# Table stage of a PEER layer: the second one-hot matrix made on ScalarE, and a ring of eight

### What does this kernel compute?

```python
# SEQ = 1024 tokens, D = 1024, N_KEYS = 128, N_EXPERTS = 16384, PEER_HEADS = 8, TOPK = 16
def peer_ffn(h, w_q, sub_keys, expert_u, expert_v):
    B, S, D = h.shape
    T = B * S
    hf = h.reshape(T, D)
    q = (hf @ w_q).reshape(T, PEER_HEADS, 2, D_HALF)
    s = jnp.einsum('thid,hind->thin', q, sub_keys)
    sv, si = lax.top_k(s, TOPK)
    cand = (sv[:, :, 0, :, None] + sv[:, :, 1, None, :]).reshape(T, PEER_HEADS, TOPK * TOPK)
    cidx = (si[:, :, 0, :, None] * N_KEYS + si[:, :, 1, None, :]).reshape(T, PEER_HEADS, TOPK * TOPK)
    top_s, pos = lax.top_k(cand, TOPK)
    eidx = jnp.take_along_axis(cidx, pos, axis=-1)
    gates = jax.nn.softmax(top_s.astype(jnp.float32), axis=-1).astype(h.dtype)
...
        u = expert_u[eb]
        act = jax.nn.gelu(jnp.einsum('thkd,td->thk', u, hb)) * gb
        return jnp.einsum('thk,thkd->td', act, expert_v[eb])
...
def reference(x, c, ...):
...
        x = x + gt1 * y                 # y: convolution and gating groups, projected
        h2 = rms_norm(x, g_norm2[l]) * (1.0 + sc2) + sh2
        x = x + gt2 * peer_ffn(h2, w_query[l], sub_keys[l], expert_u[l], expert_v[l])
    return rms_norm(x, g_final)
```

### What was edited?

The second one-hot matrix is no longer made by VectorE's comparison. ScalarE computes (index - key)^2 for each of four tokens with a Square whose bias is the token's index, and then, for the four at once, Relu(1 - that), which is 1 where they agree and 0 elsewhere. Both rings have eight places in place of four. ScalarE makes the matrices of the next quad just ahead of each copy of a quad, and TensorE waits for two semaphores at each quad.

```diff
--- before.py
+++ after.py
@@ -1349,7 +1349,7 @@
         UNITS = HEADS // NCHUNK
         HALVES = 2 * UNITS
         NQH = NQ // HALVES
-        OH = 4
+        OH = 8
         ga = Gather(ctx, nc, "t", 2, 2, experts, gates, expert_u[0], expert_v[0])
         h = sb("h_t", [P, D])
         halves_u = sb("halves_u", [P, 2, NDENSE, PAIRS], U32)
@@ -1374,6 +1374,8 @@
         by_pair_ready = sem("by_pair_ready")
         now_ready = sem("now_ready")
         hot_ready = sem("hot_ready")
+        hot2_apart = sem("hot2_apart")
+        hot2_ready = sem("hot2_ready")
         hot_used = sem("hot_used")
         quad_taken = sem("quad_taken")
         part_stored = [sem(f"part_stored{i}") for i in range(2)]
@@ -1417,6 +1419,22 @@
                 act.copy(by_pair[:, :, d * P:(d + 1) * P], pair_ps[:, :, :]).then_inc(by_pair_ready, 1)
             act.sem_inc(part_stored[0], 16)
             act.sem_inc(part_stored[1], 16)
+            act.wait_ge(keys_ready, 1)
+            act.wait_ge(by_pair_ready, NDENSE)
+
+            def make_hot2(w):
+
+                if w >= NCHUNK * NQ:
+                    return
+                act.wait_ge(hot_used, (w + 1) * QUAD)
+                o = (w % (OH // QUAD)) * QUAD
+                for q in range(QUAD):
+                    ins = act.activation(hot2[:, o + q, :], keys[:, :], ACT.Square, scale=-1.0,
+                                         bias=by_pair[:, 1, w * QUAD + q:w * QUAD + q + 1])
+                ins.then_inc(hot2_apart, 1)
+                act.wait_ge(hot2_apart, w + 1)
+                act.activation(hot2[:, o:o + QUAD, :], hot2[:, o:o + QUAD, :], ACT.Relu, scale=-1.0, bias=1.0
+                               ).then_inc(hot2_ready, 1)
 
             def take_quad(c0, c, k):
                 act.wait_ge(hot_used, (c0 + c) * CHUNK + ((k + 1) * QUAD + OH))
@@ -1426,6 +1444,7 @@
                 act.copy(to, table_ps[k % 2][:, :, :]).then_inc(quad_taken, 1)
 
 
+            make_hot2(0)
             for m in range(2 * HEADS):
                 c0, c, i = m // HALVES // 2 * 2, m // HALVES % 2, m % HALVES
                 if m > 0:
@@ -1433,6 +1452,7 @@
                         ga.diagonal(act, (m - 1) // 2, j, ident)
                 ga.gelu(act, m // 2, 0, m % 2)
                 for k in range(i * NQH, (i + 1) * NQH):
+                    make_hot2((c0 + c) * NQ + k + 1)
                     take_quad(c0, c, k)
             for j in slots_before(2 * HEADS):
                 ga.diagonal(act, HEADS - 1, j, ident)
@@ -1455,8 +1475,10 @@
                     t = (c0 + c) * CHUNK + (k * QUAD + q + 1)
                     pe.wait_ge(hot_ready, t)
                     if q == 0:
+                        pe.wait_ge(hot2_ready, (c0 + c) * NQ + (k + 1))
                         pe.wait_ge(quad_taken, (c0 + c) * NQ + (k + 1))
-                    ins = pe.matmul(table_ps[k % 2][:, q, :], hot2[:, q, :], hot1[:, q, :], start=True, stop=True)
+                    o = (t - 1) % OH
+                    ins = pe.matmul(table_ps[k % 2][:, q, :], hot2[:, o, :], hot1[:, o, :], start=True, stop=True)
                     ins.then_inc(hot_used, 1)
 
 
@@ -1504,9 +1526,7 @@
                             o = t % OH
                             dve.wait_ge(hot_used, t0 + (t + 1))
                             dve.tensor_scalar(hot1[:, o, :], keys[:, :], now[:, 0, t:t + 1], now[:, 2, t:t + 1],
-                                              ALU.is_equal, ALU.mult)
-                            dve.tensor_scalar(hot2[:, o, :], keys[:, :], now[:, 1, t:t + 1], None,
-                                              ALU.is_equal).then_inc(hot_ready, 1)
+                                              ALU.is_equal, ALU.mult).then_inc(hot_ready, 1)
                         ga.weigh(dve, n, 0, 1, n * TOPK, half)
             dve.wait_ge(ga.slot_free, (HEADS + 1) * TOPK)
             dve.tensor_copy(y_sb[:, :], y_ps[:, :, :].rearrange("p a n -> p (a n)")).then_inc(y_copied, 1)
```

### What did one profiled run look like?

One profiled execution on the slowest core, in us unless ns is written; L12 is line 12 of the kernel. 1 busy time (PEld: TensorE's weight loads), 2 busy tenths in 40 slices (PEclk: granted clock), 3 DMA queues, 4 the chain that ended last, 5 costly groups with the idle time before them and its releaser, 6 DMA issues. The chain is left out here.

```text
span 3315.0 us, 37690 instructions
## 1 busy us (share of the span) xinstructions
PE 2842.3 (86%) x10823; PEld 1653.6 (50%) x10823; DVE 2300.5 (69%) x5573; ACT 648.5 (20%) x1136; POOL 1869.4 (56%) x1833
## 2 busy tenths in 40 slices
PE   7779986667888886777976899999999999999994
PEld 1355654465555552443543455555555555555552
DVE  0199989278787875766764667677676776676766
ACT  1122221212222221322322111111111111111113
POOL 0177767024444445765765666666666666676661
PEclk9889998888998998898988899999999999999997
DMA  9500003137666666899899999999999999999994
GB/s 347 212 1 0 0 0 139 58 140 254 224 228 226 217 214 248 319 353 361 314 349 335 403 404 378 404 380 405 378 406 374 405 380 405 379 405 389 394 404 171
DMA packets 287200, 945.04 MB, mean 285 GB/s; under 512 B 27294, under 2 KB 64210, under 8 KB 284553
## 3 DMA queue, kind: packets, MB, share of 16 engines
q0 software_dynamic: 185376, 675.36, 54.0%
q1 hardware_dynamic: 101736, 268.60, 21.0%
HBM read 900.84 MB, written 43.02 MB: 285 GB/s over the span
## 5 line engine op out<-in xcount | busy, mean ns | idle before, releaser
L1661 PE MATMUL s_dense_ps<-hT_d,uT 128*128 128x384 f32 x2048 | 682.7, 487 | 0.0
L1670 PE MATMUL y_dense_ps<-v_tile,coef_dense 128*128 128x512 f32 x1536 | 680.5, 592 | 1.5 <-DVE coef_dense L1726 1.5
L867 POOL DMA_INDIRECT slots_d<-in_expert_v,wanted_d x384 | 495.6, 1291 | 208.0 <-DVE dots_d L894 109.2
L867 POOL DMA_INDIRECT slots_d<-in_expert_u,wanted_d x384 | 435.6, 1134 | 279.6 <-DVE y_all L935 169.2
L935 DVE SCALAR_TENSOR_TENSOR y_all<-slots_d,coef_d,y_all 128x1024 f32<-128x1024 f32 x384 | 497.3, 1295 | 29.5 <-DVE coef_dense L1726 13.4
L1661 PEld LDWEIGHTS s_dense_ps<-hT_d,uT 128*128 128x128 f32 x2048 | 379.8, 190 | 238.4 <-issue 1.4
L894 DVE CUSTOM_DVE_ANT_0 slots_d<-slots_d,h_d 128x1024 f32<-128x1024 f32 x384 | 446.5, 1221 | 34.4 <-DMA h_d<-h_scratch 19.0
L1670 PEld LDWEIGHTS y_dense_ps<-v_tile,coef_dense 128*128 128x128 f32 x1536 | 281.9, 190 | 308.7 <-issue 306.1
L925 PE MATMUL y_ps<-slots_r,diag_r 128*128 128x512 f32 x512 | 256.9, 666 | 115.3 <-ACT diag_r L917 105.6
L867 POOL DMA_INDIRECT slots_r<-in_expert_u,wanted_r x128 | 173.0, 1352 | 258.1 <-PE y_ps L925 227.5
L925 PE MATMUL y_ps_t<-slots_t,diag_t 128*128 128x512 f32 x512 | 252.0, 641 | 69.7 <-DMA slots_t<-in_expert_v,wanted_t 55.9
(11 more groups left out here) (215 smaller groups left out, 3330.2 us busy)
## 6 DMA issues: line engine op xcount, KB each, us to landing
u_tile<-in_expert_u SPq DMA_DIRECT2D x128, 512.0 KB, 9.5
v_tile<-in_expert_v SPq DMA_DIRECT2D x128, 512.0 KB, 7.6
table_scratch<-part SPq DMA_DIRECT2D x4, 6144.0 KB, 19.8
g_tile<-table_scratch SPq DMA_DIRECT2D x64, 384.0 KB
w_ada_sb<-in_w_ada SPq DMA_DIRECT2D x8, 2048.0 KB, 13.3
w_out_sb<-in_w_ada SPq DMA_DIRECT2D x4, 2048.0 KB, 15.1
w_proj<-in_w_in SPq DMA_DIRECT2D x4, 2048.0 KB, 11.2
w_proj<-in_w_query SPq DMA_DIRECT2D x4, 2048.0 KB, 14.9
```

The lines of the kernel that those rows point to most:

```text
L867: pool.indirect_dma_start(self.slots[:, j, :], None, table, bass.IndirectOffsetOnAxis(ap=self.wanted[:, p, j:j + 1], axis=0)).then_inc(sel ...
L1661: ins = pe.matmul(s_ps[:, :], uT[:, s % 2, t, :], hT[:, t, :], start=(t == 0), stop=(t == DT - 1))
L1670: ins = pe.matmul(y_ps[d][i][:, :], coef[:, s % 2, d * P:(d + 1) * P], v_tile[:, s % RING, i * BANK:(i + 1) * BANK], start=first, stop=last)
```

### What were the times without the change?

| | before |
|---|---|
| median of 3 runs | 3321.35 us (3319.2 to 3325.43) |
| the profiled execution | 3316.77 us, span 3315.0 us |
| PE, PEld, DVE busy | 2842.3, 1653.6, 2300.5 us |
| ACT, POOL busy | 648.5, 1869.4 us |
| one-hot matrices, L1506 (trace from 1347.9 us on) | 384 and 384 of L1508 |
| table matmuls L1459 | 768, from 1348.5 to 1782.9 us |
| granted TensorE clock, mean | 0.933 |

### Did it help?

Run time went up by 1.2%.

The changed kernel took 3361.77 us (median of 4 runs, 3360.1 to 3363.71) against 3320.27 us of the kernel before: a ratio of 1.0125 (95% interval 1.0107 to 1.0142), +41.5 us.

A forecast was written before the change was run, and what follows sets the result against it. The prediction took ScalarE to become the limit of the tail of table quads: 56 us of longer tails, less 12 us of gather waits, plus 5 us for the clock, giving 3370 us (3340 to 3400), slower 0.87.

The forecast's parts named there:

- The cause: In the tail of table quads, ScalarE becomes the limit: 2.89 us a quad, more than the 1.81 that VectorE needed.
- The tail's growth: From a round's first copy to the next diagonals: +3.5 us a round, 56 us over 16 rounds.
- the overlap: Within the tail, neighbouring ScalarE activations overlap, which takes about 0.5 us a round off the added +4.0 us.
- What waits for gathers give back: Behind four stores of the part, a longer tail lets more gathers leave earlier: some 3 us four times, 12 us.
- The granted clock: TensorE idles more in the tail, so its granted clock may fall there, adding 5 us.
- The rival: ScalarE's overlapping passes keep within VectorE's new pace; tails shrink 2.3 us in 16 rounds, about 3284 us; faster 0.07.

### Why was the prediction right, and which of its terms were off?

The forecast was 3370 us (3340 to 3400), slower; measured were 3361.77 us, 1.0125 times the kernel before. The direction and the main cause were right: ScalarE's time per quad is the cause of the slowdown. The main term was somewhat too large, and the two smaller terms were both far too small, in opposite directions.

**The cause, right.** Between rounds of combining, TensorE makes six quads of the table, the last three back to back, and there the engine that makes the one-hot matrices sets the pace. The prediction said that the change moves this from VectorE (1.81 us a quad) to ScalarE (2.89 us), which has four squares, a Relu and the copy to do in order. Measured in the changed kernel, the copies follow each other every 2.67 us with no idle time between ScalarE's passes. With the same passes added to the kernel before, written to a tile that nobody reads, the time rose to 3357.82 us (1.0112, 1.0081 to 1.0144). With one square in place of four in the changed kernel, which leaves three tokens of four without a second matrix, it was 3325.19 us, the time of the kernel before (1.0002, 0.9991 to 1.0014). So the slowdown is ScalarE's time per quad; the ring of eight and the second semaphore have no part in it that these intervals show.

**The tail's growth, 3.5 us forecast, 2.63 measured.** The tail, from a round's first copy of a quad to the next diagonals, went from 11.54 to 14.17 us, and the 16 tails together grew by 43.8 us (the first, where nothing is combined, by 4.7) where 56 were forecast. The step that was mis-sized is the overlap. The passes' durations were added up to 2.89 us a quad, and only 0.5 us in a round was taken off. But each pass begins before the one ahead of it ends: the squares start 0.85 us after the start of a copy that lasts 1.05 us. That is worth 2.89 - 2.67 = 0.22 us at each of five quads and 0.2 us at the diagonals, 1.3 us a round. The Relu was priced at 0.583 us and took 0.63, which goes the other way. Start-to-start spacing, which the trace of the kernel before has for copies followed by diagonals (0.85 us), would have given it. The Trainium skill has overlap of neighbours as a rule in "ScalarE: Activation LUTs", under "What ACT_TABLE_LOAD costs": about 280 ns + 0.833 ns per element for an ACTIVATE with a pointer as bias, and neighbours overlap by some 93 ns. By that an estimate for a square of 128 elements is 387 ns; the trace shows a median of 388 ns, and four in 1.26 us, so it agrees for the squares. A copy and the square behind it overlap by more, 0.20 us.

**What waits for gathers give back, 12 us forecast, 27.8 measured.** TensorE waited 55.9 us for rows of `expert_v` before and 28.1 us after. The prediction counted only what follows a store of the table, 12 us, and there it was close: behind three of the four stores TensorE waited, 42.0 us before and 28.1 us after, 13.8 us less. The other 13.9 us lie in five ordinary rounds, which it had at nothing. The trace of the kernel before has eleven waits: three of 7.45 to 12.6 us, and eight of 1.8 to 4.5 us, 24.8 us in sum. With tails 2.6 us longer all the short ones are gone and three waits are left, of 7.4 to 10.9 us. The prediction left out that ordinary rounds, too, were short of gathers.

**The granted clock, 5 us forecast, about 25 measured.** Before, every tail but the first ran at 1.00 (2.4 GHz), in the one looked at with TensorE 10.67 us busy of 11.60; after, it is busy 9.40 us of 14.20, the clock averages 0.89 there and 0.87 in the combining behind it, which means part of the time at 1.2 GHz. Combining a round then takes 13.4 us or more, where it was 12.3 to 12.5 at the full clock. All that is neither tail nor wait for gathers grew by 25.3 us. Matmuls that only fill the idle time of the tail, with the tail's length unchanged at 14.2 us, brought the clock back to 1.00, the combining to 11.9 us and the kernel to 3339.15 us (1.0048, 1.0031 to 1.0066). That is 22.6 of the 41.5 us of slowdown, which ran through the clock, by way of idle time that ScalarE causes. Not all of it is the change's doing: the clock of the kernel before was itself down in some rounds, and the part of the stage outside tails and waits is 6.0 us shorter in the filled kernel than in the kernel before. "TensorE: Matmul & The Clock Gate" of the Trainium skill, under "What's actually happening", says that the lower level is the default and that activity releases it; the filled tail agrees.

**The sum.** 43.8 - 27.8 + 25.3 = 41.3 us, which but for rounding is the stage's growth of 41.2; the forecast summed 56 - 12 + 5 = 49. The total came near by luck: the errors of the last two terms, 16 us too little given back and 20 us too little for the clock, nearly cancel, and the first term was 12 us too large.

**The rival, not borne out, and priced too high.** The prediction held that if ScalarE kept up, tails of 2.3 us less in 16 rounds would give 3284 us. A run with only the ring of eight tests that price: its tails are 1.83 us shorter than before, yet it took 3326.89 us, 1.0014 (1.0000 to 1.0028) of the kernel before. TensorE then waits 82.1 us for gathers in place of 55.9 and combines at a lower clock. The first rows of `expert_v` for a round can't be asked for before TensorE has combined the last slot of the round before, because GpSimd issues in order and a gather into that slot stands ahead. From there to their landing 7.2 to 9.3 us passed in this run, while its tail wanted them after 5.4 us; in the kernel before it was 7.3 us at the least, and ScalarE came to the diagonals after 7.25 us, so nothing was to spare. So a shorter tail is worth nothing here while the gathers of `expert_v` don't leave or land earlier, and VectorE's relief alone would not have paid. That this order is what holds them is read from the traces; no run changed it.

### What carries over to other kernels?

Before moving work to an engine with a low busy share, lay out its instructions in order within the stretch where they will be needed: ScalarE was busy 20% of the span and still became the limit, as 1.83 us of making and 0.85 us of a copy, counted from start to start, must pass between two quads that VectorE had fed every 1.81 us. Take the spacing of starts, not the sum of durations. Then ask of each microsecond that a stretch gains or loses what stands right behind it: here shorter tails ran into gathers, and longer ones lowered TensorE's clock for the work that followed.

### What did the runs show of the hardware that wasn't expected?

In the changed kernel TensorE idles 1.5 to 1.8 us at each of the last two quads, whose matmuls take 1.1 to 2.0 us, and ahead of the combining. The mean granted clock of its tails behind the first was 0.73 to 0.90, and 0.78 to 0.87 in the combining between them where no wait for gathers fell into it. With the gaps filled to 0.4 or 0.6 us it was 0.99 or 1.00 in both, but for the first tail and the combining with a wait for gathers.

GpSimd mostly issues gathers more slowly while VectorE makes dots. From the timeline of the run with the ring of eight alone, one gather each:

```profile
1432.76 0.94 POOL L867 DMA_INDIRECT slots_t<-in_expert_v,wanted_t  x1 [0.30 <-issue]
1434.00 0.94 POOL L867 DMA_INDIRECT slots_t<-in_expert_v,wanted_t  x1 [0.30 <-issue]
...
1437.04 1.99 POOL L867 DMA_INDIRECT slots_t<-in_expert_v,wanted_t  x1 [0.30 <-issue]
1439.33 1.98 POOL L867 DMA_INDIRECT slots_t<-in_expert_v,wanted_t  x1 [0.30 <-issue]
```

The first two are issued 1.24 us apart while VectorE compares for one-hot matrices (one input from SBUF), the last two 2.29 us apart while it makes dots of `slots_t` and `h_t` (two inputs). Of this run's gathers in the stage, the 149 with no dot under way took 0.93 to 1.06 us each. The 67 that were beside dots for 95% of their length or more had a median of 1.97 us, but 16 of them took less than 1.1. The "GPSIMD Engine Reference" of the Trainium skill, under "Specifications", lists contention with VectorE instructions that have two SBUF inputs; the trace agrees for most issues beside dots, not for all.

2.29 us is slower than the 1.7 us in which TensorE combines a slot, but it isn't why TensorE waits at the start of a round: the gather that it waits for in this round is the first one above, issued in 0.94 us, and so it is in all 14 rounds that start with such a wait. The 16 DMA engines are another limit close by. They were busy for 0.93 of the stage in the kernel before, at 341 GB/s, and in the run with the ring of eight for 1.00, at 403 GB/s, of the 30.4 us from 1436.1 us on, behind the store of the part. Which of them holds the later gathers of a round no run has separated.
